# TensorE's order inside a step of four pipelined attentions

## The edit

TensorE's list for a step is put in another order: scores of the first chunk, transposes of both heads, outputs, scores of the second chunk. The lists of VectorE and ScalarE stay as they are, and so do the waits inside each group.

```diff
                     if a is not None:
                         scores(a, 0)
                     if t is not None:
-                        transposes(t, 0)
+                        for h in range(at.heads):
+                            transposes(t, h)
+                    if u is not None:
+                        outputs(u)
                     if a is not None and at.chunks[a] > 1:
                         scores(a, 1)
-                    if u is not None:
-                        outputs(u)
-                    if t is not None and at.heads == 2:
-                        transposes(t, 1)
                     for c in fins:
                         finish(c)
```

## What the kernel has to compute

```python
def forgetting_attention(q, k, v, log_f):            # B
    def block(b):                                    # 128 queries
        s = jnp.einsum("bqhd,bkhd->bhqk", qb, k) * scale
        s = s + cq[..., :, None] - cum[:, :, None, :]
        s = jnp.where(tk[None, :] <= tq[:, None], s, -jnp.inf)
        p = jax.nn.softmax(s, axis=-1)
        return jnp.einsum("bhqk,bkhd->bqhd", p, v)
...
def chunk_relpos_attention(q, k, v, rel_table):      # D
    s = jnp.einsum("bnqhd,bnkhd->bnhqk", qc, kb) * scale
    s = s + bias[None, None]
    s = jnp.where(valid[None, :, None, None, :], s, -jnp.inf)
    p = jax.nn.softmax(s, axis=-1)
    o = jnp.einsum("bnhqk,bnkhd->bnqhd", p, vb)
```

## Where the time went without the edit

| | us |
|---|---|
| time, median of 3 | 3093.51 |
| profiled execution | 3090.86 |
| its span | 3089.0 |
| PE busy (TensorE) | 2841.3 (92%) |
| PEld busy (its weight loads) | 2078.3 (67%) |
| DVE busy (VectorE) | 1623.7 (53%) |
| ACT busy (ScalarE) | 1329.4 (43%) |

### Profiler output for the unedited kernel

How to read it: one execution, slowest core, us unless ns; L and a number is a source line. 1 busy time by engine, 2 the same in 40 slices (tenths; PEclk the granted TensorE clock), 3 DMA queues, 4 the chain that set the end, 5 groups by cost and what they waited for, 6 DMA issues and landing times. The chain is left out here.

```text
span 3089.0 us, 38275 instructions
## 1 busy us (share of the span) xinstructions
PE 2841.3 (92%) x14090; PEld 2078.3 (67%) x14098; DVE 1623.7 (53%) x3168; ACT 1329.4 (43%) x2465; POOL 162.2 (5%) x180
## 2 busy tenths in 40 slices
PE   7999999999992899999996998899999989989998
PEld 3448885788782666666655765576677775866777
DVE  1258553344456666666645558454642548536433
ACT  2242253232242555555526447543642548436422
POOL 0000000000000010111106000000000000000000
PEclk9999999999995899999998998999999999999999
DMA  9621020323425799999975200211022201100121
GB/s 358 198 48 55 28 83 1 109 82 109 152 103 184 259 358 366 362 360 364 368 231 146 61 21 8 55 28 42 15 65 99 96 14 36 48 18 18 56 82 55
DMA packets 177164, 396.99 MB, mean 129 GB/s; under 512 B 7269, under 2 KB 8325, under 8 KB 176497
## 3 DMA queue, kind: packets, MB, share of 16 engines
q1 hardware_dynamic: 159280, 331.37, 31.0%
q0 software_dynamic: 17584, 63.53, 6.3%
q10 hardware_dynamic: 144, 0.01, 0.0%
HBM read 359.17 MB, written 35.71 MB: 128 GB/s over the span
## 5 line engine op out<-in xcount | busy, mean ns | idle before, releaser
L770 PE MATMUL psum<-ring_r,kctx_r 128*128 128x512 f32 (+1 forms) x544 | 213.7, 393 | 0.0
L770 PE MATMUL psum<-ring_r,cols_r 128*128 128x512 f32 (+1 forms) x544 | 211.7, 389 | 0.0
L1939 ACT ACTIVATE ring<-ring,att 128x256 f32<-128x256 f32 (+7 forms) x256 | 173.2, 677 | 65.8 <-DVE att L2537 65.7
L1474 PE MATMUL psum<-wide 64*128 64x512 f32 (+2 forms) x704 | 157.3, 531 | 23.1 <-DVE att L2537 20.1
L2402 DVE TENSOR_TENSOR ring_r<-ring,pair_r 128x1024 fp32r<-128x1024 f32 x128 | 148.1, 1219 | 24.0 <-ACT pair_r L1834 24.0
L1357 PE MATMUL psum<-ring_r,wide_r 128*128 128x512 f32 x384 | 151.3, 394 | 0.0
L609 DVE TENSOR_TENSOR ring_r<-ring,ring_r 128x1024 fp32r<-128x1024 f32 x48 | 58.8, 1226 | 129.6 <-ACT ring_r L606 129.2
L1300 PE MATMUL psum<-small_r,ring_r 128*128 128x512 f32 x320 | 125.8, 393 | 0.8 <-DVE pair L2292 0.8
L1302 PE MATMUL psum<-small_r,ring_r 128*128 128x512 f32 x320 | 126.3, 395 | 0.0
L1834 ACT ACTIVATE pair_r<-ring 128x1024 fp32r<-128x1024 f32 x128 | 124.4, 1046 | 0.0
L1492 PEld LDWEIGHTS psum<-ident,ring 128*128 128x128 f32 x640 | 69.6, 144 | 78.2 <-issue 50.6
(11 more groups left out here) (508 smaller groups left out, 6982.9 us busy)
## 6 DMA issues: line engine op xcount, KB each, us to landing
ring<-in_w_gate SPq DMA_DIRECT2D x64, 1024.0 KB, 9.4
ring<-in_w_up SPq DMA_DIRECT2D x32, 1024.0 KB, 10.2
hidden<-in_w_up SPq DMA_DIRECT2D x32, 1024.0 KB, 9.9
hidden<-in_w_down SPq DMA_DIRECT2D x32, 1024.0 KB, 7.6
pair<-in_w_down SPq DMA_DIRECT2D x32, 1024.0 KB, 7.7
ring<-in_w_ada SPq DMA_DIRECT2D x24, 1024.0 KB, 13.7
ring<-in_w_in SPq DMA_DIRECT2D x24, 1024.0 KB, 7.3
ring<-in_even_w_in SPq DMA_DIRECT2D x16, 1024.0 KB, 13.7
```

Source lines behind the costliest of these rows:

```text
L770: self.eng.matmul(outp, XHIGH[b][:, k, :], low[:, k, 0:wd], start=False, stop=False)
L1474: mm = pe.matmul(bank(2 * (q % 2) + h)[:, 0:n], qT2[row, c, span(b)], kT2[row, 0 if name == "C" else c, k:k + n], start=True, stop=not dia ...
L1939: act.activation(sv, sv, ACT.Exp, bias=nmx[:, q:q + 1], scale=-1.0, accum_out=esum[:, r:r + 1]).then_inc(S(name + "_e"), 1)
```

## Forecast, written ahead of the run

The prediction took TensorE to bound B, C and D. Waits at bank 5 of 19 us in B and 13 us in D, 32 us, less 13 us saved by grouping, made 19 us slower: 3112 us, range 3095 to 3132.

## On the chip

The kernel needs nearly the same time, 0.5% more.

The changed kernel takes 3107.96 us (median of 5 runs, 3107.32 to 3111.82) where the kernel before takes 3093.51 us (5 runs, 3090.52 to 3096.08): a ratio of 1.005, interval 1.0035 to 1.0064, so some 14 us or 0.5% slower. The profiled execution's span grew from 3089.0 to 3106.0 us.

The account below looks back on a forecast made before the run.

Parts of the forecast that it names:

- the step it had read: A narrow step of B: VectorE needs about 3.5 us through emptying bank 5, so TensorE waits about 1.3 us.
- the three joins: Changes of matmul group removed in two steps of B and D, counted at 0.1 us saved each.
- The other way that was named: VectorE's idle time keeps it ahead, bank 5 is never waited for, 13 us gained, 3080 us; chance of faster 0.12.

## Review

### Why the prediction was right, and where a size was off

**The main cause.** The change costs 14 us (3093.51 to 3107.96 us, ratio 1.005, interval 1.0035 to 1.0064) because TensorE, the busiest engine in B and D, two of the kernel's four attentions A to D, now waits for one PSUM bank. In every second step of B and D the pair of heads being transposed has more than four key blocks, and the blocks past the fourth of both heads go through bank 5, which VectorE empties between them. Those waits were 0.3 us in B before and 14.1 us after, and 26.7 us over all attentions after (34.2 us by the weight loads' rows, in 32 waits: 16 steps each in B and D). From the start of a head's fourth transpose to the start of its fifth, the first into bank 5, TensorE took 16.1 us more than before in B and 15.1 us more in D, 31.2 us together. With only VectorE's emptying of that bank moved to the front of its step, the waits were 5.5 us and the kernel took 3091.04 us, against 3092.94 us for the kernel before on the same chip; 10.0 of the 31.2 us remained. Most of the wait is thus VectorE's queue in front of the emptying. The Trainium skill, "Perfetto Trace Analysis", section "Optimizing Tensor Performance", advises rotating independent matmul groups through different banks, so that one group's emptying overlaps the next group's matmuls. The trace shows what that overlap is worth: with the outputs between the two uses of bank 5 the wait was 0.3 us in B, and with only head 1's first four transposes between them 14.1 us, or 4.4 us once VectorE emptied the bank first.

**It takes both moves.** The forecast held that the second-chunk scores come too late and that the two heads stand too close. With the scores late but head 1's transposes left last, the kernel took 3093.87 us, no difference that could be measured; B cost 0.8 us and D 0.2 us more than before. With the heads together but the scores ahead of the outputs it took 3097.07 us; B cost 5.1 us and D 2.6 us more. Both together cost 12.0 and 7.1 us, more than the sum. Late scores alone only move VectorE's work into a pile, and the pile hurts when a bank is needed from it at once.

**The size of the wait.** The forecast took 1.3 us for the step it had read, 1.2 us on average 16 times in B and 0.8 us 16 times in D, 32 us in all. The same kind of step measured 1.08 us by the matmul row and 1.32 us by the weight load's. From matmul to matmul B lost 16.1 us, so 1.0 us a step, and D 15.1 us, 0.94 us a step: B's was taken too long and D's too short, and that the total came within 1 us was in part luck. The 1.3 us owes something to luck as well. The forecast put the work that VectorE takes up to the end of that emptying at 3.5 us by adding up the lengths of its rows, but the rows overlap, and it took 3.06 us in the trace after the change (2203.05 to 2206.11). On the other side the forecast let VectorE start together with the next step's scores on TensorE, and it started 0.21 us after them, so the two errors cancel in part.

**The saving by grouping.** The forecast counted 0.1 us for each change between kinds of matmul that falls away: 5 us in B, 5 us in D and 3 us in C, 13 us. It was more: 4.1 us in B and 8.0 us in D (what the waits added less what the stretches grew) and 4.7 us in C, 16.8 us. In C, where nothing else acts, a step fell from 2.17 to 2.03 us, so the size is 0.14 us. In B one of the three joins did not come about: the second-chunk scores and the next step's scores do not stand side by side there, as the matmuls that add the causal mask (line 1478 of the kernel) lie between them. With these scores back ahead of the outputs, B gave nearly as much, 3.9 us, and D only 4.3 us.

**Attention A.** The forecast put A at nothing, as VectorE is nearer the limit there; A cost 1.5 us (133.0 to 134.5 us). It is the order of outputs and second-chunk scores: A took 134.5 to 135.2 us in the three kernels with the outputs first and 133.1 us in the one with the scores first. VectorE is A's busiest engine but for TensorE (109.5 of 135 us), and it takes the second chunk's maxima, which now come later, ahead of its copy of the outputs. TensorE's wait for that copy rose from 2.9 to 5.1 us, and was 2.4 us with the scores first.

**The sum.** Forecast by attention: A 0, B +14, C -3, D +8, so +19 us; measured +1.5, +12.0, -4.7 and +7.1, so +15.9 us in the trace: 31.2 us of wait less 16.8 us of saving, and A. The other way that was named, that bank 5 is never waited for and only the grouping is left, is ruled out by the waits; with most of the wait gone the time was 3091.04 us, not the 3080 us that was worked out for it, as about 10 us at bank 5 and 1.9 us in A remained.

### What to carry to other kernels

When an engine's list is put in a new order, look up for each single buffer how much of the other engine's queue must run between its two uses, and count how much work of one's own is left to cover it; the busy shares (VectorE 56% in B after the change) do not show that. Grouping matmuls of one kind did pay here (0.14 us a step in C), but where a buffer was reused inside the group, in B and D, the wait cost more than the grouping gave. A cheap mend can be on the other side: emptying the scarce bank first brought the kernel back to the time of before, with TensorE's list left as it was changed.

### What was unexpected

The emptying's place in the list mattered more than its length: D empties one block (0.29 us) where B empties up to four (0.67 us for four), and yet the waits came out nearly alike, 12.6 and 14.1 us. Inside B, too, TensorE waited 1.30 us for an emptying of one block (0.27 us, 2232.73) and 1.08 us for one of four blocks (0.67 us, 2205.44). And a large new wait can be free: ScalarE's exponentials waited 46.9 us for VectorE in B after the change (13.3 us before), and just as long in the kernel that was as fast as before.
